# The output weights and the copy of x loaded in eight pieces each, and three loads of x moved behind the last shuffle

## The edit

The load of `WOUT` (2 MB written, from 4 MB of float32) becomes eight loads of 128 rows of `w_out` each. GpSimd issues one in each of the steps 5 to 12 of the fifth round, behind the `X` of three steps earlier. The copy of x (8 MB) becomes eight copies of 256 rows: five are issued in head 1, behind its projections 1, 4, 7, 10 and 13, and three in head 3, behind its projections 4, 8 and 12; before, the one copy was issued behind the first gate product of head 1. On the SyncE queue the three loads `xb` 0 to 2 of batch 0, the three loads `xr` 4 to 6 of batch 1 and the load of `GG` in batch 1 change places with the shuffles 12 to 15: all 16 shuffles now come first, and `GG` in batch 1 comes ahead of `xr` 4 to 6.

```diff
-    q.wait_ge(("rgate", 0, 1, 0))
-    dma(out=M.out[0], in_=M.x[0]).then_inc(s.up("xcopy", by=16), 16)
+
+    def copy(i, *after):
+        q.wait_ge(after)
+        rows = slice(i * L // 8, (i + 1) * L // 8)
+        dma(out=M.out[0, rows, :], in_=M.x[0, rows, :]).then_inc(s.up("xcopy", i, by=16), 16)
+
+    for i in range(5):
+        copy(i, "proj", 0, 1, 3 * i + 1)
     q.wait_ge(("gg", 1))
     dma(out=M.gg_scr, in_=M.gg_row[0:2, :]).then_inc(s.up("ggw", by=16), 16)
+    for i in range(5, 8):
+        copy(i, "proj", 0, 3, 4 * i - 16)
...
-    for r in range(12):
+    for r in range(16):
         shuffle(0, r)
     for t in range(3):
         load_xb(t)
-    for r in range(12, 16):
-        shuffle(0, r)
     load_GG(0)
...
-    for r in range(12):
+    for r in range(16):
         shuffle(1, r)
+    load_GG(1)
     for t in range(4, 7):
         load_xr(t)
-    for r in range(12, 16):
-        shuffle(1, r)
-    load_GG(1)
...
-        if (h, sd, p) == (3, 1, 3):
-            q.wait_ge(("rgate", b, 3, 3))
-            dma(out=M.WOUT, in_=M.wout_d.rearrange("(k p) c -> p k c", p=128)).then_inc(s.up("wout", b, by=16), 16)
...
-        retention_order(b, ST=ST)
+        def F(r):
+
+            if 5 <= r < 13:
+                kc = r - 5
+                q.wait_ge(("rgate", b, 3, 3), ("X", b, r - 3))
+                dma(out=M.WOUT[:, kc, :], in_=M.wout_d[kc * 128:(kc + 1) * 128, :]).then_inc(
+                    s.up("wout", b, kc, by=16), 16)
+
+        retention_order(b, F=F, ST=ST)
         if b == 0:
-            q.wait_ge(("xcopy",))
+            q.wait_ge(("xcopy", 7))
...
-                q.wait_ge(("wout", b), ("OT", b, 3, 0))
+                q.wait_ge(("wout", b, 7), ("OT", b, 3, 0))
```

## The program it belongs to

```python
h = modulate(rms_norm(x, g_pre), shift, scale)               # adaLN
f_in, f_gate, q, k, v, r_gate = split(h @ w_in)              # 1024 -> 512+512+4*512
q, k = axial_rotary(q) * QK_SCALE, axial_rotary(k)           # 4 heads of 128
ret = bidirectional_retention(q, k, v, ..., st_fwd, st_bwd)  # chunks of 128, states from ctx
fourier = einsum(real(fft2(f_in, axes=(tokens, channels of a group))), w_fourier) * silu(f_gate)
y = concat([fourier, gated_retention(ret, r_gate, gn)]) @ w_out
x_next = x + gate * rms_norm(y, g_post)
```

## Baseline

| | |
|---|---|
| median of 3 executions | 755.4 us (755.36 to 756.83) |
| the profiled execution | 758.14 us, span of its slowest core 755.8 us |
| spans of the 8 cores | 746.8 to 755.8 us |
| TensorE, VectorE, ScalarE busy | 81%, 54%, 54% of the span |
| fifth round of batch 0 / of batch 1 | from about 270 / 613 us |
| granted clock, 290 to 322 us / 633 to 664 us | 0.90 / 0.89 (270 to 290 us: 1.00) |
| ScalarE held by shuffles (`ACT R L890 <- DMA R<-R`) | 15.6 us in 4 waits, the longest 6.7 us |
| load of `WOUT` issued | at 274.3 and 617.7 us |
| shuffles issued, batch 0 | first at 279.7 us, last at 320.1 us |
| copy of x issued | at 164.3 us |
| longest wait of TensorE between 120 and 215 us | 3.8 us, put down to issue, at 202 us |

### Profiler output for the unedited kernel

One profiled execution on the slowest core, in us unless ns is written; L12 is line 12 of the kernel. 1 busy time (PEld: TensorE's weight loads), 2 busy tenths in 40 slices (PEclk: granted clock), 3 DMA queues, 4 the chain that ended last, 5 costly groups with the idle time before them and its releaser, 6 DMA issues.

```text
span 755.8 us, 13633 instructions; the slowest of 8 cores (746.8 to 755.8 us)
## 1 busy us (share of the span) xinstructions
PE 611.7 (81%) x4272; PEld 355.5 (47%) x4272; DVE 406.2 (54%) x929; ACT 407.3 (54%) x779; POOL 108.0 (14%) x301
## 2 busy tenths in 40 slices
PE   0328667979799797799888899989989898778994
PEld 0315444655566454445444455645646455443441
DVE  2034655675766752412466655665766652424876
ACT  6038844473662952554777656284572852643332
POOL 4000021222213130000012121212213121000000
PEclk9999979999999999999999999999999998999998
DMA  8999556069993047530199996003000018440784
GB/s 184 178 205 309 89 69 101 1 90 162 168 158 67 2 65 101 130 68 1 58 219 214 180 137 87 2 1 112 1 2 2 1 22 136 116 62 1 235 294 166
DMA packets 30305, 79.35 MB, mean 105 GB/s; under 512 B 2966, under 2 KB 13462, under 8 KB 30108
## 3 DMA queue, kind: packets, MB, share of 16 engines
q1 hardware_dynamic: 14988, 49.62, 26.1%
q0 software_dynamic: 15248, 28.88, 25.3%
HBM read 77.99 MB, written 25.17 MB: 136 GB/s over the span
## 4 chain that ended last, share of the span: by engine, by line
PE 57%; DVE 12%; DMA 10%; ACT 10%; issue 9%; POOL 1%; DVEq 1%; another core or an unknown queue 0%; SPq 0%; ACTq 0%; POOLq 0%
PE ps L629 14%; PE ps L705 11%; ACT R L890 8%; PE ps L637 6%; DMA R<-w_in 6%; PE ps L510 6%; PE ps L612 4%; DVE R L1092 4%; DMA R<-R 4%; DVE R L1084 3%; DVE R L1089 2%; PE ps L566 2%; PE ps L657 2%; ACT L890 1%; PE ps L647 1%
## 5 line engine op out<-in xcount | busy, mean ns | idle before, releaser
L890 ACT ACTIVATE R<-ps 128x512 bf16<-128x512 f32 (+6 forms) x366 | 217.2, 626 | 289.2 <-PE ps L629 99.8
L629 PE MATMUL ps<-R 128*128 128x384 bf16 x1024 | 188.8, 333 | 24.0 <-DMA R<-w_in 10.5
L629 PEld LDWEIGHTS ps<-R 128*128 128x128 bf16 x1024 | 97.9, 100 | 87.9 <-issue 33.3
L1084 DVE TENSOR_TENSOR R<-R 128x1024 bf16<-128x1024 bf16 (+4 forms) x212 | 111.9, 567 | 23.3 <-ACT R L890 12.4
L1092 DVE SCALAR_TENSOR_TENSOR R<-R,ps 128x128 f32<-128x128 f32 x240 | 83.3, 347 | 76.6 <-PE ps L657 45.1
L705 PE MATMUL ps<-R 128*128 128x512 bf16 x512 | 113.3, 379 | 0.3 <-DVE R L1084 0.3
L475 POOL CAST R<-R 128x128 bf16<-128x128 f32 x240 | 72.5, 303 | 258.3 <-DVE R L1092 258.2
L890 ACT ACTIVATE R<-R 128x512 bf16<-128x512 bf16 (+7 forms) x164 | 96.1, 624 | 6.5 <-DMA R<-x 2.2
L1084 DVE TENSOR_TENSOR R<-ps,R 128x512 bf16<-128x512 f32 (+2 forms) x82 | 50.3, 633 | 57.4 <-PE ps L540 48.2
L705 PEld LDWEIGHTS ps<-R 128*128 128x128 bf16 x512 | 49.4, 98 | 57.6 <-issue 1.3
L890 ACT ACTIVATE R<-ps,R 128x128 bf16<-128x128 f32 (+1 forms) x138 | 56.4, 517 | 24.9 <-DVE R L1092 23.8
(11 more groups left out here) (70 smaller groups left out, 505.7 us busy)
## 6 DMA issues: line engine op xcount, KB each, us to landing
R<-x SPq DMA_DIRECT2D x48, 512.0 KB, 7.1
out<-R POOLq DMA_DIRECT2D x16, 512.0 KB, 9.3
out<-R SPq DMA_DIRECT2D x16, 512.0 KB, 4.1
R<-w_in POOLq DMA_DIRECT2D x6, 1024.0 KB, 18.9
R<-w_ada POOLq DMA_DIRECT2D x8, 512.0 KB, 24.0
R<-w_out POOLq DMA_DIRECT2D x2, 2048.0 KB, 18.6
R<-R SPq DMA_DIRECT2D x64, 64.0 KB
R<-ctx SPq DMA_DIRECT2D x4, 512.0 KB, 14.6
```

What stands on the lines that cost most here:

```text
L629: ins = e.matmul(ps[k][:, 0:384], M.hT[:, ic, t * 128:(t + 1) * 128], W(ic, 1024 + h * 512, 1408 + h * 512), start=ic == 0, stop=ic == 7)
L890: return e.activation(out=out, in_=in_, func=func, **kw)
L1084: return e.tensor_tensor(out=out, in0=in0, in1=in1, op=op)
```

## Measured

New time over old: 0.9879, so faster.

The changed kernel takes 747.66 us (median of 4 executions, 746.44 to 747.87), the kernel before beside it 755.38 us. The ratio is 0.9879, 95% interval [0.9859, 0.9899]: 9.1 us less, between 7.6 and 10.7 us. The forecast was 743.5 us, between 739 and 750.5 us.

The account below looks back on a forecast made before the run. TensorE was taken to bound the kernel nearly everywhere around the change. Pauses, slow matmuls and the wait ahead of the Fourier stage summed to 14.9 us, less 3 us for late shuffles and VectorE: 743.5 us, between 739 and 750.5 us.

Parts of the forecast that it names:

- The main cause: Fifth round of each batch: the 2 MB weight load delays shuffles, ScalarE holds a PSUM bank, TensorE idles 5.34 and 3.63 us.
- The step that failed: Fifth rounds: four X buffers cover most of the shuffles' lag; pauses and slow matmuls go, 5.34 + 1.36 and 3.63 + 1.72 us.
- the wait ahead of the Fourier stage: Batch 1: its last shuffles no longer queue behind three loads of x, which removes 1.82 us.
- shuffles that would still come late: Fifth rounds: 3 us taken off the sum for late shuffles and VectorE's steps standing closer behind TensorE.
- A piece: Weight load in the fifth rounds: each eighth takes 18.6 / 8 = 2.3 us, against a step of about 2.8 us.
- VectorE's part: Fifth rounds: VectorE's steps stand closer behind TensorE; shares the 3 us taken off with late shuffles.
- The clock: Matmuls slowed after the fifth-round pauses regain speed: 1.36 us in batch 0, 1.72 and about 1 us in batch 1.
- The copy was counted as zero: Copy of x, 58.7 us wherever it lies: spreading may spare or repeat one 3.8 us instruction wait; counted zero.
- The other side: Every step: copies and weight loads stretch fetches and shuffles by half a microsecond, pauses return, about 758 us; slower 0.04.

## Review

### Why the prediction was near, and which of its terms were mis-sized

**The main cause held.** The forecast said that TensorE stands still in the fifth round of each batch because one 2 MB load of the output weights delays the shuffles, which hold ScalarE's buffers and with them a PSUM bank. With only that load cut into eight pieces the median core became 7.8 us shorter; with the eight pieces moved behind all shuffles and everything else as in the changed kernel, it took 739.0 us against 755.1 us of the kernel before beside it, and TensorE had no wait for ScalarE in either round. The weights' traffic beside the shuffles is the cause of the pauses, and spreading it is most of the 9.1 us. The Trainium skill, "DMA: Bandwidth & Descriptors", section "Issuing engines are not separate DMA queues", says that DMAs started by different engines run on the same 16 DMA engines and interleave. The runs agree: the weights come from GpSimd's queue, the shuffles from SyncE's, and the shuffles no longer hold TensorE up once the weights are out of their way.

**The step that failed: the four buffers should cover most of the lag, and both pauses go with the slow matmuls behind them.** The sum was 14.9 us for the pauses, the slow matmuls and the wait ahead of the Fourier stage, less 3 us for shuffles that would still come late: 11.9 us. Cutting the weights and putting the shuffles ahead of the loads of x brought 7.1 us (5.1 to 9.2). A piece was counted as an eighth of the whole load, 2.3 us of the queues in a step of 2.8 us; from issue to landing it took 6.8 us, with the DMA engines 0.83 busy, and one DMA of a shuffle on the slowest core still took 9.6 us (10.9 us in the kernel before). TensorE kept pauses of 0.8 to 2.4 us for ScalarE in 14 of the 16 fifth rounds of the eight cores, where it had 2.6 to 5.3 us in all of them. With the weights out of the way the two rounds with their gates shrank by 7.4 and 6.8 us on the median core, 14.2 us together. The changed kernel's shrank by 5.6 us in one profiled execution and by 9.3 us in another, so shuffles that still come late cost 5.0 to 8.6 us, where the forecast had taken off 3 us. That term was too small by 2 to 6 us. The shortfall of 4.8 us against the 11.9 us is the forecast's error, made smaller by about 1 us that the copy gave. The 14.9 us themselves were near the 14.2 us, in part by luck: they were read on the slowest core, whose two rounds with their gates took 118.8 us, 17.3 us more than the 101.5 us of every core with the weights out of the way.

**VectorE's part was foreseen as a risk and became part of the cost.** A late shuffle now also holds ScalarE ahead of the square root of head 3's normalization, VectorE waits for the root, and TensorE for VectorE: 2.5 to 3.2 us in place of 1.3 us in 8 of the 16 rounds of one execution. It isn't VectorE's own work: with the weights behind the shuffles it is 1.3 us on every core.

**The clock: its term was not gained on the slowest core.** The forecast counted 1.36 and 1.72 us and about 1 us more for matmuls that ran slowly behind the pauses. In batch 0 a pause of 2.62 us for VectorE was followed by eight projection matmuls in 3.46 us in place of 1.90 us. In batch 1 eight take 1.89 us behind a pause of 2.35 us, but the first 16 of the gates take 5.24 us, 3.62 us in the kernel before: the slow stretch came later. The granted clock between 633 and 664 us was 0.94 there, 0.89 in the kernel before. Over both rounds and their gates the slow matmuls cost about 4.7 us on the slowest core of the changed kernel and about 4.5 us on that of the kernel before (an estimate from the starts of the matmuls, 0.22 us apart at the fast pace). With the weights behind the shuffles none of them is slow, and the granted clock is 1.00 in that stretch.

**The wait ahead of the Fourier stage, 1.82 us, was read from one core and counted whole.** Of the eight cores of the kernel before, three show it in batch 1 (1.8, 1.0 and 0.3 us). Four show it in batch 0 (0.6 to 1.7 us), where the forecast counted nothing. With the order alone changed the median core moved by 0.7 us, within its scatter. The wait is gone in the changed kernel, and what it was worth is not resolved. With the weights in pieces and the old order it was 0.6 to 2.5 us on four of eight cores, so the new order is part of what the pieces need.

**The copy was counted as zero.** It was forecast to spare or repeat one wait for instructions. It spared it: in four kernels with the whole copy, 18 of 30 cores had 1.7 to 5.9 us of idle time put down to issue between 160 and 270 us, and in four kernels with the copy in pieces all 32 cores had 0.2 us. From head 1 to the fifth round that is 2.6 us on the median core between the two profiled executions compared first, but that of the kernel before was a long one (107.4 us). In the three other kernels with the whole copy this stretch took 106.1 to 106.6 us, in the four with the pieces 104.4 to 104.7 us, about 1.9 us less, which is also what the median core gained in the direct comparison of the changed kernel with and without the pieces. The slowest core sets the metric; the pieces moved it by about 1 us there, unresolved. Alone the pieces moved nothing that could be measured, and why is not settled.

**The other side.** The forecast feared that the pieces would stretch the instruction fetches and the shuffles of every step and bring the pauses back, to about 758 us. The fetches were not stretched: with the copy in pieces no idle time put down to issue was over 0.2 us. The shuffles were, and 5.0 to 8.6 us of the pauses and of what follows them stayed in the two rounds, but 14.2 us were to be had there, and so the kernel is faster.

### What to carry to other kernels

When a large load delays small transfers that hold buffers, look first for a time when no such transfer is in flight, and cut the load into pieces only if there is none. Here the output weights had room: loaded behind the last shuffle, in eight pieces issued together, they cost one wait of 0.7 us, and the kernel took 739.0 us (one whole load there was not tried), where the pieces between the shuffles left it at 746 to 748 us. Price a piece by what it takes beside the other traffic (6.8 us here), not only by dividing the time of the whole (2.3 us), and compare the summed traffic of a step with the step's length.

### What was not expected of the hardware

A small transfer beside a running large one can be late by many microseconds: on the slowest cores one of the two 64 KB DMAs of a shuffle took 10.9 us beside the whole weight load, and 9.6 us beside its pieces. With the weights out of the way no shuffle was late enough to hold TensorE. The chain of waits of the kernel before has the first of them as

```profile
280.56 10.88 DMA R<-R
```

The one DRAM-to-DRAM copy of 8 MB kept TensorE from going on although no operand was missing: 3.8 us on the slowest core, up to 5.2 us on others. Its packets were about 64 KB long, as the DMA queues of the kernel before show for 196 to 206 us on its slowest core (packets, MB, share of 16 engines):

```profile
q1 hardware_dynamic: 31, 2.03, 119.9%
...
q8 instruction: 1, 0.02, 0.7%
```

The pauses are named only "issue" in the profile, but the second line tells more. In four kernels with the whole copy TensorE has 28 such pauses of over 1 us between 160 and 270 us (30 cores), and in every one of them one packet of 16 KB on this instruction queue started between 1.3 us before and 2.3 us after the start of the pause; TensorE went on 0.8 to 1.6 us after that packet had ended. So these pauses are waits for instructions. That the fetch was late because of the copy's long packets is inferred from the pauses' absence with the copy in pieces.

The Trainium skill, "Runtime: NRT & Kernel Launch", section "Instruction fetch mechanics", says that an engine's sequencer fetches its next 16 KiB of instructions through a DMA queue of its own while it works on the current ones, and calls the cost mostly hidden. The trace agrees on the size, with 36 packets of 0.59 MB in all on this instruction queue (a second one has 33 packets of 0.27 MB). On the cost it agrees with the copy in pieces, where no pause is over 0.2 us; while the whole copy ran, the cost was not hidden.
